# One decoder layer on one core: norms taken behind the recurrence, modulation groups moved into later waits, and wide products without a reader around compression

**Profiler page.** One profiled execution on the slowest core, in us unless ns is written; L12 is line 12 of the kernel. 1 busy time (PEld: TensorE's weight loads), 2 busy tenths in 40 slices (PEclk: granted clock), 3 DMA queues, 4 the chain that ended last, 5 costly groups with the idle time before them and its releaser, 6 DMA issues.

```text
span 1046.3 us, 16872 instructions
## 1 busy us (share of the span) xinstructions
PE 946.0 (90%) x6771; PEld 778.3 (74%) x6771; DVE 353.9 (34%) x849; ACT 356.0 (34%) x740; POOL 309.8 (30%) x235
## 2 busy tenths in 40 slices
PE   2899949989988699979797988999999999999998
PEld 1544636777847544456566988999999999999997
DVE  2200272524256468843424115322222222310001
ACT  3103024612033157744614235333333333312120
POOL 0003030312320900007053464444344343523431
PEclk9799977998765569999997998999999999999999
DMA  9922520402177700039573231323323323334330
GB/s 324 329 101 80 201 80 28 168 10 87 75 281 171 193 1 1 2 103 282 160 205 84 61 101 50 92 81 90 93 81 89 93 81 89 83 98 109 104 96 22
DMA packets 129295, 117.28 MB, mean 112 GB/s; under 512 B 13870, under 2 KB 107755, under 8 KB 128987
## 3 DMA queue, kind: packets, MB, share of 16 engines
q1 hardware_dynamic: 124496, 100.64, 31.6%
q0 software_dynamic: 4720, 15.55, 4.8%
HBM read 110.88 MB, written 9.45 MB: 115 GB/s over the span
## 4 chain that ended last, share of the span: by engine, by line
PE 82%; DVE 5%; DMA 4%; issue 3%; ACT 3%; POOL 1%; SPq 1%; DVEq 0%; POOLq 0%
PE bank L1459 14%; PE bank L1460 14%; PE bank L1461 14%; PE bank L861 6%; PE bank L959 6%; PE bank L1187 4%; PE bank L950 3%; PE bank L936 3%; PE bank L943 3%; DMA z<-in_w_ada_dram 2%; PE bank L902 2%; PE bank L1244 2%; PE bank L1274 2%; DMA ring<-in_w_ada_dram 2%; PE bank L1075 1%
## 5 line engine op out<-in xcount | busy, mean ns | idle before, releaser
L1460 PE MATMUL bank<-feat_r,ring_r 128*128 128x272 f32 x672 | 193.7, 288 | 0.0
L1459 PE MATMUL bank<-qk_r,ring_r 128*128 128x272 f32 x672 | 193.5, 288 | 0.0
L1461 PE MATMUL bank<-qk_r,ring_r 128*128 128x272 f32 x672 | 193.2, 288 | 0.0
L830 POOL TENSOR_TENSOR ring_r<-ring,ring_r 128x1024 fp32r<-128x1024 f32 x44 | 108.9, 2477 | 146.9 <-ACT ring_r L1872 146.9
L1461 PEld LDWEIGHTS bank<-qk_r,ring_r 128*128 128x128 f32 x672 | 126.5, 188 | 0.0
L1459 PEld LDWEIGHTS bank<-qk_r,ring_r 128*128 128x128 f32 x672 | 126.3, 188 | 0.0
L1460 PEld LDWEIGHTS bank<-feat_r,ring_r 128*128 128x128 f32 x672 | 126.0, 187 | 0.0
L807 POOL DMA_DIRECT2D z<-in_cache_kv_dram x64 | 34.2, 536 | 149.6 <-PE bank L861 108.4
L1872 ACT ACTIVATE ring_r<-ring 128x1024 fp32r<-128x1024 f32 x44 | 46.1, 1053 | 88.7 <-DMA ring<-in_w_gate_dram 85.3
L861 PE MATMUL bank<-cs,room 128*128 128x128 f32 (+3 forms) x293 | 48.1, 308 | 27.4 <-DMA room<-in_nsa_norm_dram 11.8
L861 PEld LDWEIGHTS bank<-cs,room 128*128 128x128 f32 (+3 forms) x293 | 37.2, 159 | 34.2 <-issue 15.1
(11 more groups left out here) (432 smaller groups left out, 2017.3 us busy)
## 6 DMA issues: line engine op xcount, KB each, us to landing
ring<-in_w_ada_dram SPq DMA_DIRECT2D x10, 2048.0 KB, 8.3
ring<-in_w_up_dram SPq DMA_DIRECT2D x22, 512.0 KB, 3.8
ring<-in_w_gate_dram SPq DMA_DIRECT2D x22, 512.0 KB, 3.8
ring<-in_w_in_dram SPq DMA_DIRECT2D x3, 2048.0 KB, 7.8
room<-in_cache_kv_dram SPq DMA_DIRECT2D x32, 192.0 KB, 3.0
ring<-in_cache_kv_dram SPq DMA_DIRECT2D x32, 192.0 KB, 3.7
z<-in_w_ada_dram SPq DMA_DIRECT2D x2, 2048.0 KB, 20.2
z<-in_cache_kv_dram POOLq DMA_DIRECT2D x64, 64.0 KB, 4.3
```

Of the source, the lines that this page charges most:

```text
L830: pool.tensor_tensor(rounded(low), low, high_part(high), ALU.subtract).then_inc(u_split, 1)
L1459: pe.matmul(dst, rounded(high), rounded(x_high), start=first, stop=False)
L1460: pe.matmul(dst, rounded(high), rounded(x_low), start=False, stop=False)
L1461: return pe.matmul(dst, rounded(low), rounded(x_high), start=False, stop=last)
```

**Timings so far.**

| | us |
|---|---|
| median of 3 runs | 1044.39 (1038.85 to 1047.99) |
| profiled execution, time | 1047.96 |
| its span | 1046.3 |
| TensorE busy | 946.0 (90%) |
| VectorE, ScalarE, POOL busy | 353.9, 356.0, 309.8 |
| mean granted TensorE clock | 0.921 |

**Task.**

```
mod = silu(c) @ w_ada + b_ada            # 6 x 1024 columns: 12 groups of 512
h   = rms(x) * (1 + sc1) + sh1
z   = h @ w_in                           # gq gk | gv | ga | gr | nq | kc vc ks vs kw vw | ng
o_g = gla(gq, gk, gv, decay(ga))         # recurrence in 4 tiles of 128 tokens x 2 pairs of heads
o_g = rms(o_g) * gla_norm * silu(gr)
q, ks, kw = rms(nq), rms(ks), rms(kw)    # per head of 64 columns, with a gain
kc, vc    = compress(kc, w_ck), compress(vc, w_cv)     # 32 rows -> 1, stride 16
o_n = compressed, selected and window attention, 8 heads, merged by sigmoid gates
x   = x + g1 * (concat(o_g, rms(o_n)) @ w_out)
x   = x + g2 * convffn(rms(x) * (1 + sc2) + sh2)
```

**Patch.**

1. **silu of gr**: ScalarE's exponentials move from behind unit 10 to behind unit 8, and VectorE's part from behind unit 11 to behind unit 9. weights_high(1) stays behind unit 10.
2. **Norms**: squares and their sums for q, for the prompt's part of the GLA output and for ks run directly behind the last step of the recurrence; those for kw and the samples later. The roots of both kinds are taken together. VectorE multiplies q into qn, five tiles at other places, ahead of unit 27's copy. The GLA multiplies (og) stand where they stood; the squares in front of them are gone.
3. **Modulation**: groups 9, 10 and 11 go from before the q transposes to behind the transposes of ks and kw (9) and into the loop of block scores (10 and 11). Their row copies go to ScalarE. Group 10 is loaded into feat.
4. **Loads**: block weights before group 9, constants before group 10; the cache pages wait for kv_ok too.
5. **Transposes** of kc and vc come first, into banks 1 and 3; those of ks and kw behind compression. Compression no longer waits for the constants, for ks and kw or for all groups; the fold does.
6. **filler**: 15 products of the identity with gr, 128x512, whose bank nobody reads: 4 before compression, 8 in it (one at every fourth j), 3 before the block scores.
7. The mask multiply in block_weights stays only for t = 0. hb_free comes right behind gla_over.

```diff
-PLACE = [0, 1, 2, 3, 0, 1, 0, 1, 4, 0, 0, 1, 1, 0, 0, 0, 1, 0]
+PLACE = [0, 1, 2, 3, 0, 1, 0, 1, 4, 0, 0, 1, 1, 0, 0, 0, 5, 0]
...
             w_ada = A["w_ada"].rearrange("l (k p) n -> (l p) k n", p=P)
             w_in = A["w_in"].rearrange("l (k p) n -> (l p) k n", p=P)
+            def load_block_weights():
+                for kv, name, ld in ((1, "w_cv", ld_wv), (0, "w_ck", ld_wk)):
+                    halves = A[name][0].rearrange("(h j) d e -> h d j e", h=2)
+                    for g in range(G):
+                        for h in range(2):
+                            sp.dma_start(wp[kv][g * DH:(g + 1) * DH, :, h * DH:(h + 1) * DH], halves[h]).then_inc(ld, 16)
...
+                if item == ("a", 9):
+                    sp.wait_ge(*KC2_DONE)
+                    load_block_weights()
+                if item == ("a", 10):
+                    sp.wait_ge(st_gla, 32)
+                    sp.dma_start(cs[:, EC:CW], cst[:, EC:CW]).then_inc(ld_consts, 16)
...
-            sp.wait_ge(*DONE[-2])
-            for kv, name, ld in ((1, "w_cv", ld_wv), (0, "w_ck", ld_wk)):
-                halves = A[name][0].rearrange("(h j) d e -> h d j e", h=2)
-                for g in range(G):
...
-            sp.wait_ge(st_gla, 32)
-            sp.dma_start(cs[:, EC:CW], cst[:, EC:CW]).then_inc(ld_consts, 16)
...
             numbers = {b: page_numbers(b) for b in range(3)}
             sp.wait_ge(q_t, R + 1)
+            sp.wait_ge(kv_ok, 1)
             sp.wait_ge(*DONE[-1])
             sp.wait_ge(st_gla, 32)
...
+            def filler(b, n):
+                for _ in range(n):
+                    pe.matmul(bank[b][:, :], ident, gr[:, 0, 0:SEQ], start=True, stop=True)
...
-            for m in range(9, 12):
-                ada_flip(m - 1)
-                ada_group(m)
-            ada_flip(11)
...
-            pe.wait_ge(gla_over, 1)
             pe.wait_ge(unit_act, 15)
             pe.wait_ge(unit_dve, 14)
+            pe.wait_ge(mod_ok, 8)
+            for j, (c, b) in enumerate(((Z_KC, 1), (Z_VC, 3))):
+                for t in range(QT):
+                    last = flip(bank[b][:, t * P:(t + 1) * P], z[:, t, c:c + P])
+                last.then_inc(k_t, 1)
+            ada_flip(8)
+            pe.wait_ge(gla_over, 1)
             pe.wait_ge(qn_ok, TILES)
...
             for r in range(R):
                 for t in range(QT):
-                    last = flip(bank[4 + r][:, t * P:(t + 1) * P], qn[:, t, r * P:(r + 1) * P])
+                    last = flip(bank[4 + r][:, t * P:(t + 1) * P], qn[t][:, r * P:(r + 1) * P])
...
-            pe.wait_ge(kT_ok, 5)
-            pe.wait_ge(ld_consts, 32)
-            pe.wait_ge(qT_ok, R + 1)
-            pe.wait_ge(mod_ok, 12)
...
-            def compress(dst, kv, keys, first=0, last=CST):
+            def compress(dst, kv, keys, first=0, last=CST, between=None):
                 for j in range(first, last):
+                    if between is not None and j % 4 == 3:
+                        filler(between, 1)
                     for g in range(G):
...
+            pe.wait_ge(kT_ok, 2)
+            filler(1, 4)
+            pe.wait_ge(qT_ok, R)
             for kv, ld, b in ((1, ld_wv, 6), (0, ld_wk, 4)):
                 pe.wait_ge(ld, 64)
                 compress(lambda g: bank[b + g][:, 0:32], kv,
-                         lambda part, j: kT[part, kv, j:j + CST * 31 + 1:CST]).then_inc(cmp_pe, 1)
+                         lambda part, j: kT[part, kv, j:j + CST * 31 + 1:CST], between=1).then_inc(cmp_pe, 1)
+            pe.wait_ge(kv_ok, 1)
+            pe.wait_ge(mod_ok, 9)
+            for c, b in ((Z_KS, 1), (Z_KW, 2)):
+                for t in range(QT):
+                    last = flip(bank[b][:, t * P:(t + 1) * P], z[:, t, c:c + P])
+                last.then_inc(k_t, 1)
+            pe.wait_ge(qT_ok, R + 1)
+            for j, c in enumerate((Z_KS, Z_KW)):
+                last = flip(bank[0][:, j * NS:(j + 1) * NS], z[0:NS, QT, c:c + P], NS)
+            last.then_inc(k_t, 1)
+            ada_group(9)
+            pe.wait_ge(ld_consts, 32)
             for n, (kv, b) in enumerate(((1, 6), (0, 4))):
                 pe.wait_ge(cmp_dve, n + 1)
                 fold(lambda part: bank[b][part, 0:NCP], lambda g, h: praw[:, kv, g, h:h + NCP]).then_inc(cmp_pe, 1)
@@ -1207,7 +1224,12 @@
             flip(bank[7][:, 0:P], vrep.rearrange("p a b -> p (a b)")).then_inc(cmp_pe, 1)
             pe.wait_ge(cmp_dve, 4)
             pe.matmul(bank[6][:, 0:NCP], const("pair"), ksq[:, 0:NCP], start=True, stop=True).then_inc(cmp_pe, 1)
+            ada_flip(9)
+            pe.wait_ge(kT_ok, 5)
+            filler(1, 3)
             pe.wait_ge(cmp_dve, 6)
+            pe.wait_ge(kT_ok, 5)
...
+                if t % 2 == 0:
+                    ada_group(10 + t // 2)
+                else:
+                    ada_flip(10 + t // 2)
...
+            pe.wait_ge(mod_ok, 12)
...
-                if n == 10:
-                    a.wait_ge(unit_act, 6)
+                if n == 8:
+                    a.wait_ge(unit_act, 5)
                     a.wait_ge(unit_dve, 4)
                     a.wait_ge(samp_ok, 2)
                     for p in range(2):
                         last = a.activation(silu[p], gr[:, 2 * p:2 * p + 2, :], ACT.Exp, scale=-1.0)
                     last.then_inc(mx_act, 1)
+                if n == 10:
                     weights_high(1)
                     sample_rows_out(3)
...
+            def squares(job, src):
+                if job >= 2:
+                    a.wait_ge(qss_ok, job - 1)
...
+                a.activation(buf, src, ACT.Square).then_inc(qsq_ok, 1)
+            a.wait_ge(unit_dve, 9)
+            a.wait_ge(o_ok, 2 * QT)
+            for t in range(TILES):
+                squares(t, z[0:ROWS[t], t, Z_Q:Z_KC])
+            for t in range(QT):
+                squares(TILES + t, z[:, t, 0:512])
+            a.wait_ge(unit_dve, 11)
+            squares(TILES + QT, z[:, 0:QT, Z_KS:Z_KS + P])
+            a.wait_ge(qss_ok, TILES + QT + 1)
...
+            a.activation(gss[:, 0:QT, 0:H], gss[:, 0:QT, 0:H], ACT.Exp, scale=-0.5)
...
             unit_out_of_bank(EARLY + 14)
...
-            a.wait_ge(qss_ok, TILES)
...
+            LATE_JOBS = TILES + QT + 1
+            squares(LATE_JOBS, z[:, 0:QT, Z_KW:Z_KW + P])
+            squares(LATE_JOBS + 1, z[0:NS, QT, Z_KS:Z_KW + P].rearrange("p (a b) -> p a b", b=P)[:, 0:3:2, :])
+            a.wait_ge(sg_ok, 4)
+            squares(LATE_JOBS + 2, z[0:NS, QT, 0:512])
+            a.wait_ge(qss_ok, LATE_JOBS + 3)
+            steps.mark(a.activation(gss[0:NS, QT, 0:H], gss[0:NS, QT, 0:H], ACT.Ln, bias=eps[0:NS], scale=1.0 / DV))
...
+            a.activation(gss[0:NS, QT, 0:H], gss[0:NS, QT, 0:H], ACT.Exp, scale=-0.5).then_inc(mx_act, TILES + 1)
+            a.activation(knew[:, 0:QT, 0:G], knew[:, 0:QT, 0:G], ACT.Exp, scale=-0.5)
+            a.activation(knew[0:NS, QT, :], knew[0:NS, QT, :], ACT.Exp, scale=-0.5).then_inc(qrs_ok, 1)
...
+            def ada_row_out(m):
+                a.wait_ge(ada_out, m + 1)
+                a.activation(ada_rows(m), ada_bank(m)[:, :], ACT.Copy).then_inc(ada_row, 1)
+            ada_row_out(9)
...
             for t in range(QT):
                 a.wait_ge(cs_ok, t + 1)
                 a.activation(csc[t % 2], csc[t % 2], ACT.Exp).then_inc(ce_ok, 1)
+                if t % 2:
+                    ada_row_out(10 + t // 2)
...
-                if n == 11:
+                if n == 9:
                     v.wait_ge(samp_out, 2)
...
+            for t in range(TILES):
+                square_sums(t, sq[0:ROWS[t], t, 0:8], ROWS[t], G * R, DH)
+            for t in range(QT):
+                square_sums(TILES + t, gss[:, t, 0:H], P, H, DV)
+            square_sums(TILES + QT, sq[:, 0:QT, 8:10], P, QT, G, DH)
             v.wait_ge(sg_out, 2)
...
                 link(v.tensor_tensor(s0[:, :, p, :], s0[:, :, p, :], spread(ebs[:, p, :], DV), ALU.mult))
+            v.wait_ge(qrs_ok, 1)
+            for t in range(TILES):
+                m = ROWS[t]
+                src = z[0:m, t, Z_Q:Z_KC].rearrange("p (g r d) -> p g r d", g=G, r=R)
+                dst = qn[t][0:m].rearrange("p (r g d) -> p g r d", g=G, r=R)
+                rs = sq[0:m, t, 0:8].rearrange("p (g r) -> p g r", g=G)
...
             last.then_inc(gla_over, 1)
...
+            v.memset(nss[:, 0:1], 0.0).then_inc(hb_free, 1)
...
+            square_sums(LATE_JOBS, knew[:, 0:QT, 0:G], P, QT, G, DH)
+            square_sums(LATE_JOBS + 1, knew[0:NS, QT, :], NS, 2 * G, DH)
+            square_sums(LATE_JOBS + 2, gss[0:NS, QT, 0:H], NS, H, DV)
+            for j, b in enumerate((1, 3)):
+                v.wait_ge(k_t, j + 1)
+                v.tensor_copy(kT[:, j, 0:SEQ], bank[b][:, :]).then_inc(kT_ok, 1)
...
+            prompt = [z[:, 0:QT, c:c + P].rearrange("p t (g d) -> p t g d", g=G) for c in (Z_KS, Z_KW)]
+            sample = [z[0:NS, QT, c:c + P].rearrange("p (g d) -> p g d", g=G) for c in (Z_KS, Z_KW)]
```

(55 more changed lines are left out.)

82 lines of the change are left out of this document (27 added, 55 removed).

**Effect.** The edit saved 2.4% of the run time.

| | before | after |
|---|---|---|
| median | 1043.69 us (1038.85 to 1047.99, 6 runs) | 1019.22 us (1014.77 to 1020.71, 6 runs) |
| profiled execution, time / span | 1047.96 / 1046.3 us | 1014.77 / 1013.1 us |

The ratio is 0.9755, with a 95% interval of 0.9724 to 0.9785: 24.5 us faster between the medians, and the interval leaves "no change" out. The forecast was 1020 us, out of 13.7 us for the silu and 10.6 us for the path to attention. The sum held, but its terms didn't, and most of what follows is about that.

The account below looks back on a forecast made before the run. Bound by a chain of TensorE work with two waits, 13.44 us at 139.4 (VectorE) and 15.94 for w_ada at 294. 13.7 + 10.6 = 24.3 us off the median 1044.4 gives 1020 us, range 1008 to 1034.

Parts of the forecast that it names:

- Part 1: Silu two units earlier: TensorE restarts at 141.6, saving 11.2 us, plus 2.5 from the clock; 13.7 us, between 11.2 and 18.4.
- The clock term: Gate and first wide products, 14.4 us at 0.50 before: an earlier restart gets more full clock, 2.5 us (bounds 0 to 7.2).
- Part 2: Norms: squares on ScalarE, reductions and q multiplies on VectorE beside the recurrence, costing 0 to 1 us, 7 without cover.
- Part 3: Path from the recurrence's end (299) to attention: loads off the path, compression at full clock; 10.6 us saved, between 6.0 and 15.3.
- The sum's case: Ahead of compression: 20 q transposes at the lower clock, 4.22 us, with the clock rising only at 308.2, during the fillers.
- the middle: Compression to attention: 15.3 us saved if the clock holds, 6.0 if it falls before the loop; 10.6 taken between them.
- The likeliest case: Whole kernel: the sum of the silu and path gains, 1010 to 1029 us, 74%.
- rival B: Attention: the clock stays at 1.00 into it, up to 4.6 us more saved, 1011 us; 8%.
- C: Compression: fillers don't lift the clock through it, attention starts 9.4 us late, 1040 us; 8%.
- D: Hole at 139.4: something other than VectorE's seventh copy holds TensorE, so the early silu doesn't pay, 1034 us; 6%.
- E: Slower: fillers don't lift the clock through compression, and it stays at 0.50 deep into attention, up to 1060 us; 4%.
- The rule on transposes: Before compression: the skill page says transposes don't engage the full clock; by it the gain would be 2.6 us smaller.

Follow-up runs that it names:

- again: The changed kernel itself, unaltered, run again beside later experiments: median 1020.27 us, ratio 0.9783 to the kernel before.
- ScalarE's copies: The changed kernel with ScalarE instead of VectorE copying units 11 and 13 out of their banks: 1008.45 us, ratio 0.9666 to before.
- copies, no middle: The changed kernel with ScalarE copying units 11 and 13 and without the eight fillers inside compression: 1011.41 us, ratio 0.968 to before.
- the silu alone: The kernel before with only the silu block moved two units earlier on ScalarE and VectorE: 1036.63 us, ratio 0.9941 to before.

**Why the prediction was right, and where it was not.**

The range and the sum held, the sum partly by luck. By its own steps, with "again" against before:

- **Part 1, 13.7 us forecast, 9.5 measured.** The exponentials came early, nobody else waited, and VectorE's seventh copy set the restart, all as said. Mis-sized was the step "from their end to the restart of TensorE lay 152.84 - 134.05 = 18.8 us": it carried the multiplies over at 2.87 us, without asking what POOL does at their new time. With POOL kept away the hole is 2.22 us, as forecast; as built it is 5.05. The clock term fell with it, 1.1 for 2.5: the products restart 2.9 us later, and by then the clock is down. With the hole of 2.22 that term measures 3.9 (26.58 against 22.72).
- The Trainium skill, page "SBUF — State Buffer", section "Who interferes with whom", says that a VectorE instruction with both inputs in SBUF contends with a GpSimd instruction that reads SBUF, and it calls the hold on the port pair that they share an exclusive lock. The silu multiplies are of that kind, and this case agrees in that each engine is slower beside the other: 2.87 us alone, 5.70 beside the subtraction, single ones 0.94 to 1.78 us. Whether one engine fully blocks the other, instruction by instruction, no row shows.
- **Part 2, 0 to 1 us.** Nothing of it is seen on TensorE: the recurrence took 119.0 against 119.7, and what follows it is less than forecast. The q multiplies took 3.87 us beside POOL, where before, with POOL idle, they had taken 3.09, but had cover.
- **Part 3, 10.6 us forecast, 13.1 measured, 13.8 with the recurrence's 0.7.** The transposes follow without a DMA wait, as said. The clock was already up in both profiles of after, so the q transposes took 2.3 us and not the 4.22 that the sum had. The sum's case is the commoner one here: of the eleven profiles with the four wide products ahead of compression, four have 9.0 us from the recurrence's end to compression, and seven have 11.5 to 11.9. Compression with fillers took 16.8, not 14.8: the products of 32 columns came at 64 ns and not 61, and a filler between them cost 1.06 us and not 0.88. Block scores began 40.0 us behind the recurrence's end (forecast 37.5), and the loop took 16.1 as on the good side of the range. The step that chose "the middle" between 6.0 and 15.3 stood for the clock in the loop; the measured 13.1 lies nearer the end where the clock holds.
- **Attention, 0 forecast, 4.2 measured.** The likeliest case left this out; rival B had it with 4.6 us and 8%. So B's gain was real, but not its mechanism: the clock did not stay at 1.00 into attention, it fell in the loop, which I had called the reason against it, and came back 3.1 us after attention's start. The twelve profiles with this part of the change have either 78.2 to 78.9 or 83.2 us here, and after happens to be of the first kind.
- **The rivals.** C (fillers don't lift the clock): excluded, 1.00 throughout compression with them and 0.50 without. Its price was not measured, since no run had the fillers in compression at 0.50; without any filler the path is 4 us shorter, and its sum with attention the same. D (early silu doesn't pay): excluded by the hole, and by its 0.73 us with ScalarE's copies. E: excluded.
- **The sum.** 24.3 forecast against 27.7 between the profiled spans, and 24.5 between the medians. It was taken from the median of 1044.4 and the profiled execution lay 3.6 over that, which the text said; that the result was met to 1 us is luck. One term was 4.2 too large and two were 3.2 and 4.2 too small, against that offset, and 2.5 and 4.2 of what was gained beyond the forecast hang on where the clock fell in these profiles.

The rule on transposes that the prediction set aside ("TensorE: Matmul & The Clock Gate", Part 4, in the Trainium skill) has two profiles against it. Where the recurrence ended at 0.50, the clock rose 5.3 us into the q transposes and what follows them (284.44 to 289.7 in "copies, no middle"), as before's did among transposes alone, but the fillers had then begun 1.1 us earlier, so such rows settle nothing. In "the silu alone" no wide product stands there: only transposes ran from 305.92 to 311.9 us, the clock was 0.50 from 306.5 to 309.5, rose just behind that, and was 1.00 from 310 on. With before's rows that makes two cases in which it rose while TensorE did nothing but transpose. In the kernel without fillers it did not rise: there the q transposes (4.22 us) end before a wait of 1.60 us, and the clock is 0.50 through all of 282.6 to 306.5.

**What to carry to other kernels.**

When work is moved in time, read what each other engine does at its new place: a VectorE multiply with two SBUF inputs that lands beside a GpSimd subtraction can take twice as long, and a hole is made of such pieces. Taking waits away paid most here (a hole from 13.44 to 0.73 us, a path from 69.1 to 51.9), but not every time: with the og multiplies early a stretch lost 6 us and the total nothing. Products whose only use is the clock were at best even over the stretch as a whole. Try the kernel without any of them first, and compare more than one execution of each, since the clock is not granted alike in all of them. When a step is shortened and the total doesn't move, compare the granted clock of the longest stage behind it first.

**What was not expected of the hardware.**

- The four silu multiplies: 2.87 us with POOL idle, 5.70 beside its subtraction, whose own last three went from 3.18 to 4.63 us. The og multiplies: 3.09 us with POOL idle, 3.62 beside its products of the constants.
- The clock of 1.00 outlasted the stop of TensorE at 135.2 by 3.9 us, and came back at 152.7, 3.5 us into the wide products of L959.
- Sixteen narrow records and one wide product (two records) in turn kept 1.00 over all 16.8 us of compression; without any wide product the same stage ran at 0.50 throughout, and was still 2.9 us shorter; with four ahead of it and none inside, it had 1.00 for about its first 4 us and 0.50 behind them.
- The same kernel's spans differ by 5.5 us between two profiles (1013.1 and 1018.6); 4.3 us of that lie ahead of 139 us, at mean granted clocks of 1.00 and 0.95 there.
